# In-place layer-norm application on VectorE and ScalarE, contraction-outer first feed-forward pairs, feed-forward groups of 6, 8 and 8

**Profile.** How to read it: one execution, slowest core, us unless ns; L and a number is a source line. 1 busy time by engine, 2 the same in 40 slices (tenths; PEclk the granted TensorE clock), 3 DMA queues, 4 the chain that set the end, 5 groups by cost and what they waited for, 6 DMA issues and landing times.

```text
span 2213.7 us, 32717 instructions; the slowest of 8 cores (2206.3 to 2213.7 us)
## 1 busy us (share of the span) xinstructions
PE 1983.9 (90%) x11208; PEld 1014.2 (46%) x11208; DVE 958.7 (43%) x1383; ACT 754.9 (34%) x1271; POOL 325.9 (15%) x396
## 2 busy tenths in 40 slices
PE   0699989879997998899989999988999899889994
PEld 0365754334444743344436665433444464334441
DVE  0256653543224535443256665354322543543225
ACT  0266542440115324301156653253011532530115
POOL 1000100220002202200031000022000310220004
PEclk9899999989999999899999999998999999999997
DMA  8746734325435633375342124332443473334432
GB/s 188 166 80 110 144 99 83 54 39 89 79 65 96 164 75 79 62 173 105 58 97 67 30 50 110 70 58 48 76 86 58 103 174 58 67 53 79 78 48 77
DMA packets 58961, 193.44 MB, mean 87 GB/s; under 512 B 6832, under 2 KB 6832, under 8 KB 57520
## 3 DMA queue, kind: packets, MB, share of 16 engines
q0 software_dynamic: 38016, 136.20, 36.3%
q1 hardware_dynamic: 20784, 55.14, 7.4%
HBM read 300.24 MB, written 18.87 MB: 144 GB/s over the span
## 4 chain that ended last, share of the span: by engine, by line
PE 78%; DVE 7%; issue 5%; ACT 4%; DMA 4%; POOL 3%; DVEq 0%; SPq 0%; ACTq 0%; POOLq 0%
PE ps L366 73%; DVE t_t L832 3%; POOL t_t L834 2%; DMA wring<-w_ada 2%; PE ps L803 2%; PE ps L620 1%; PE ps L575 1%; DVE T L848 1%; DMA T<-xT 1%; DVE T L944 1%; ACT L816 1%; DMA bias_t<-bias_tab 1%; ACT st_t L816 0%; DVE st_t L814 0%; DMA outT<-sg_t 0%
## 5 line engine op out<-in xcount | busy, mean ns | idle before, releaser
L366 PE MATMUL ps<-T,wring 128*128 128x512 bf16 x5248 | 1190.4, 385 | 81.8 <-ACT T L845 33.2
L366 PEld LDWEIGHTS ps<-T,wring 128*128 128x128 bf16 x5248 | 518.2, 99 | 723.2 <-issue 124.0
L366 PE MATMUL ps<-hT,wring 128*128 128x512 bf16 x1792 | 420.7, 386 | 19.8 <-ACT hT L448 13.9
L985 ACT ACTIVATE sg_t<-ps 128x512 f32<-128x512 f32 x176 | 104.8, 596 | 672.7 <-PE ps L366 672.6
L986 DVE TENSOR_TENSOR T<-ps,sg_t 128x512 bf16<-128x512 f32 x176 | 121.6, 691 | 462.9 <-PE ps L366 440.6
L944 DVE SCALAR_TENSOR_TENSOR T<-ps,GA,T 128x512 f32<-128x512 f32 x256 | 191.8, 749 | 210.3 <-PE ps L366 209.0
L366 PEld LDWEIGHTS ps<-hT,wring 128*128 128x128 bf16 x1792 | 171.6, 99 | 230.3 <-issue 43.2
L834 POOL TENSOR_TENSOR t_t<-t_t,st_t 128x512 f32<-128x512 f32 x128 | 185.7, 1464 | 243.3 <-DVE t_t L832 243.1
L366 PE MATMUL ps<-wring,hT 128*128 128x256 bf16 x1856 | 218.5, 277 | 2.0 <-ACT u_t L487 1.7
L366 PEld LDWEIGHTS ps<-wring,hT 128*128 128x128 bf16 x1856 | 188.1, 108 | 22.6 <-issue 2.9
L832 DVE TENSOR_TENSOR t_t<-T,st_t 128x512 f32<-128x512 f32 x128 | 157.8, 1256 | 0.0
(11 more groups left out here) (75 smaller groups left out, 1017.6 us busy)
## 6 DMA issues: line engine op xcount, KB each, us to landing
wring<-w_gate POOLq DMA_DIRECT2D x44, 512.0 KB, 6.1
wring<-w_up POOLq DMA_DIRECT2D x44, 512.0 KB, 6.6
T<-xT SPq DMA_DIRECT2D x16, 1024.0 KB, 10.1
T<-xT SPq DMA_DIRECT2D x32, 512.0 KB, 10.9
wring<-w_down POOLq DMA_DIRECT2D x32, 512.0 KB, 7.2
outT<-sg_t SPq DMA_DIRECT2D x64, 256.0 KB, 3.6
wring<-w_ada POOLq DMA_DIRECT2D x24, 512.0 KB, 9.1
wring<-w_pi POOLq DMA_DIRECT2D x16, 512.0 KB, 6.5
```

The source lines that it names most:

```text
L366: fns = [lambda lhsT=lhsT, rhs=rhs, i=i: nc.tensor.matmul(psum[bank][:, cols[0]:cols[1]], lhsT, rhs, start=(i == 0), stop=(i == n - 1)) fo ...
L985: k.op(ACT, lambda: nc.scalar.activation(sg_t[:, si, :], psum[bg][:, :], AF.Silu), reads=[ps_reg[bg]], writes=[r_sg[si]])
```

**Starting point.**

| | before |
|---|---|
| time, median of 3 | 2216.81 us (2216.37 to 2219.59) |
| profiled execution, its own time | 2214.8 us |
| span of its slowest core | 2213.7 us (cores 2206.3 to 2213.7 us) |
| PE busy | 1983.9 us (90%) |
| DVE, ACT, POOL busy | 958.7 us (43%), 754.9 us (34%), 325.9 us (15%) |
| mean granted TensorE clock, slowest core | 0.961 |

**Reference program.**

```python
# merged = sigmoid(ga) * branch_a + sigmoid(gb) * branch_b   (attention and pooling branches)
mixer_out = merged @ w_out[l]                                 # 1024 -> 1024
x = layer_norm(DEEPNORM_ALPHA * x + g1 * mixer_out, ln1_g[l], ln1_b[l])
h2 = x * (1.0 + sc2) + sh2
ffn = (jax.nn.silu(h2 @ w_gate[l]) * (h2 @ w_up[l])) @ w_down[l]   # 1024 -> 2816 -> 1024
x = layer_norm(DEEPNORM_ALPHA * x + g2 * ffn, ln2_g[l], ln2_b[l])
```

**Patch.** The norm is applied in place in `T1`. The mean is copied out of PSUM by ScalarE; per chunk VectorE subtracts the mean and multiplies by the reciprocal deviation, and ScalarE writes `h2` (first norm) or the output tile (second norm), which is stored from `T1`. GpSimd, `t12_t` and `sg_t` have no part in it any more. The gain and bias of the first norm for the residual (`x1_chunks`) follow later, among the feed-forward units of tile 1. The first three gate and up pairs of each tile run as `f1_block`: the contraction chunk is the outer loop, and six PSUM banks are open at once. The feed-forward groups have 6, 8 and 8 hidden chunks in place of 8, 8 and 6, and the loading and modulation of the next sequence's input (`s0_early`) begins after the first group instead of within it. The output stores have eight semaphores in place of four. The removed functions are those of the listing above and are cut here.

```diff
-FGROUPS = ((0, 8), (8, 16), (16, 22))
+FGROUPS = ((0, 6), (6, 14), (14, 22))
-        tl_o = [Tl(k.sem(f"do{i}")) for i in range(4)]
+        tl_o = [Tl(k.sem(f"do{i}")) for i in range(8)]
-        def ln_finish(key, tt):
+        def ln_moments(key, tt):
             bm, bq = stat[key]
             s0, s1 = 1 + 2 * tt, 2 + 2 * tt
+            k.op(ACT, lambda: nc.scalar.copy(st_t[:, s1, :], psum[bm][:, :]), reads=[ps_reg[bm]], writes=[r_st[s1]])
             k.op(ACT, lambda: nc.scalar.activation(st_t[:, 0, :], psum[bm][:, :], AF.Square), reads=[ps_reg[bm]], writes=[r_st[0]])
+
+        def ln_rstd(key, tt):
+            bm, bq = stat[key]
+            s0, s1 = 1 + 2 * tt, 2 + 2 * tt
             k.op(DVE, lambda: nc.vector.tensor_tensor(st_t[:, 0, :], psum[bq][:, :], st_t[:, 0, :], ALU.subtract),
                  reads=[ps_reg[bq], r_st[0]], writes=[r_st[0]])
             k.op(ACT, lambda: nc.scalar.activation(st_t[:, 0, :], st_t[:, 0, :], AF.Ln, bias=eps_t[:, 0:1]),
                  reads=[r_st[0], r_const], writes=[r_st[0]])
             k.op(ACT, lambda: nc.scalar.activation(st_t[:, s0, :], st_t[:, 0, :], AF.Exp, scale=-0.5), reads=[r_st[0]], writes=[r_st[s0]])
-            k.op(DVE, lambda: nc.vector.scalar_tensor_tensor(st_t[:, s1, :], psum[bm][:, :], -1.0, st_t[:, s0, :], ALU.mult, ALU.mult),
-                 reads=[ps_reg[bm], r_st[s0]], writes=[r_st[s1]])
             ps_held[bm] = False
             ps_held[bq] = False

-        tix = [0]
+        def ln_center(m, tt):
+            yoff = m * 1024 + tt * 512
+            yap, yreg = aT1.A(yoff, [[1, 512]]), aT1.R(yoff, 512)
+            k.op(DVE, lambda: nc.vector.tensor_tensor(yap, yap, st_t[:, 2 + 2 * tt, :], ALU.subtract),
+                 reads=yreg + [r_st[2 + 2 * tt]], writes=yreg)
+
+        def ln_scale(m, tt):
+            yoff = m * 1024 + tt * 512
+            yap, yreg = aT1.A(yoff, [[1, 512]]), aT1.R(yoff, 512)
+            k.op(DVE, lambda: nc.vector.tensor_tensor(yap, yap, st_t[:, 1 + 2 * tt, :], ALU.mult),
+                 reads=yreg + [r_st[1 + 2 * tt]], writes=yreg)
+
+        def ln1_chunk(b, m, tt):
+            ln_scale(m, tt)
+            yoff = m * 1024 + tt * 512
+            k.op(ACT, lambda: nc.scalar.activation(
+                h2ap(m, tt), aT1.A(yoff, [[1, 512]]), AF.Identity, bias=sc(B2, m, b), scale=sc(G2, m, b)),
+                reads=aT1.R(yoff, 512) + [r_m2], writes=h2regs(m, tt))
+
+        def ln1_steps(b, tt):
+            cen = [lambda m=m: ln_center(m, tt) for m in range(KC)]
+            fin = [lambda m=m: ln1_chunk(b, m, tt) for m in range(KC)]
+            out = [cen[0]]
+            for m in range(KC):
+                if m + 1 < KC:
+                    out.append(cen[m + 1])
+                out.append(fin[m])
+            return out
+
+        def x1_chunks(tt):
+            def mk(m):
+                def f():
+                    yoff = m * 1024 + tt * 512
+                    yap, yreg = aT1.A(yoff, [[1, 512]]), aT1.R(yoff, 512)
+                    k.op(ACT, lambda: nc.scalar.activation(yap, yap, AF.Identity, bias=prm[:, 1, m:m + 1], scale=prm[:, 0, m:m + 1]),
+                         reads=yreg + [r_const], writes=yreg)
+                return f
+            return [mk(m) for m in range(KC)]
+
+        def ln2_chunks(b, t0, tt):
+            def mk(m):
+                def f():
+                    ln_center(m, tt)
+                    ln_scale(m, tt)
+                    yoff = m * 1024 + tt * 512
+                    yap, yreg = aT1.A(yoff, [[1, 512]]), aT1.R(yoff, 512)
+                    k.op(ACT, lambda: nc.scalar.activation(yap, yap, AF.Identity, bias=prm[:, 3, m:m + 1], scale=prm[:, 2, m:m + 1]),
+                         reads=yreg + [r_const], writes=yreg)
+                    oi = oix[0]
+                    oix[0] = (oi + 1) % 8
+                    k.dma(SP, tl_o[oi], [(outT[b, m * P:(m + 1) * P, t0 + tt * 512:t0 + tt * 512 + 512], yap)], reads=yreg)
+                return f
+            return [mk(m) for m in range(KC)]
+
+        oix = [0]
         six = [0]
...
-        def ln_norm(m, tt):
-            tix[0] = (tix[0] + 1) % 4
-            ti = tix[0]
-            s0, s1 = 1 + 2 * tt, 2 + 2 * tt
...
-        def ln1_units(b, tt):
-            out = [lambda: ln_finish((b, 1, tt), tt)]
...
-        def ln2_units(b, t0, tt):
-            out = [lambda: ln_finish((b, 2, tt), tt)]
...
-                st["n", c] = st.get(("n", c), 0) + 1
-                if st["n", c] == st["need", c]:
...
+                f1_close(fl, tt, st, bg, bu)
             return u
+
+        def f1_close(fl, tt, st, bg, bu):
+            c = fl // 2
+            st["n", c] = st.get(("n", c), 0) + 1
+            if st["n", c] == st["need", c]:
+                wfree(st["g", c])
+                wfree(st["u", c])
+            six[0] = (six[0] + 1) % 4
+            si = six[0]
+            k.op(ACT, lambda: nc.scalar.activation(sg_t[:, si, :], psum[bg][:, :], AF.Silu), reads=[ps_reg[bg]], writes=[r_sg[si]])
+            k.op(DVE, lambda: nc.vector.tensor_tensor(actT_ap(fl, tt * 512, 512), psum[bu][:, :], sg_t[:, si, :], ALU.mult),
+                 reads=[ps_reg[bu], r_sg[si]], writes=actT_regs(fl, tt * 512))
...
+        def f1_block(b, f0, fls, tt, st, pre):
+            banks, slots = [], []
+            for fl in fls:
+                c = fl // 2
+                if ("g", c) not in st:
+                    st["g", c] = wload(wfull(w_gate[(f0 + fl) // 2]))
+                    st["u", c] = wload(wfull(w_up[(f0 + fl) // 2]))
+                for nm in ("g", "u"):
+                    banks.append(new_bank())
+                    slots.append((st[nm, c], ((f0 + fl) % 2) * 128))
+            for kk in range(KC):
+                for f in pre.get(kk, ()):
+                    f()
+                for bk, (sl, fo) in zip(banks, slots):
+                    k.group([lambda bk=bk, sl=sl, fo=fo: nc.tensor.matmul(
+                        psum[bk][:, :], wv(sl, kk, fo, 128), h2ap(kk, tt), start=(kk == 0), stop=(kk == KC - 1))],
+                        reads=[r_w[sl]] + h2regs(kk, tt), writes=[ps_reg[bk]], inc=(kk == KC - 1))
+            for i, fl in enumerate(fls):
+                f1_close(fl, tt, st, banks[2 * i], banks[2 * i + 1])
...
+            last = b == NB - 1 and hf == 1
...
+            ca, cb = ln1_steps(b, 0), ln1_steps(b, 1)
             run(da)
             run(db[:2])
-            bg = ln1_units(b, 0)
-            run(db[2:], bg, 2)
-            while bg:
-                bg.pop(0)()
+            ln_moments((b, 1, 0), 0)
+            db[2]()
+            ln_rstd((b, 1, 0), 0)
+            ca.pop(0)()
+            run(db[3:8], ca, 2)
+            x1 = x1_chunks(0) + x1_chunks(1)
             for fgi, (f0, f1) in enumerate(FGROUPS):
                 nf = f1 - f0
                 st = {("need", c): 4 for c in range(nf // 2)}
                 if fgi == 0:
-                    order = [(fl, 0) for fl in range(6)] + [(fl, 1) for fl in range(6)] + [(fl, tt) for tt in range(2) for fl in range(6, nf)]
+                    f1_block(b, f0, (0, 1, 2), 0, st, {
+                        3: ca + [stats_flush],
+                        5: [lambda: ln_moments((b, 1, 1), 1), lambda: ln_rstd((b, 1, 1), 1)]})
+                    run([f1_unit(b, f0, 3 + i, 0, st) for i in range(3)], cb, 4)
+                    f1_block(b, f0, (0, 1, 2), 1, st, {3: cb})
+                    bg = x1
+                    run([f1_unit(b, f0, 3 + i, 1, st) for i in range(3)], bg, 3)
+                    while len(bg) > 4:
+                        bg.pop(0)()
                 else:
                     order = [(fl + i, tt) for fl in range(0, nf, 2) for tt in range(2) for i in range(2)]
-                units = [f1_unit(b, f0, fl, tt, st) for fl, tt in order]
-                if fgi == 0:
-                    run(units[:1])
-                    stats_flush()
-                    bg = ln1_units(b, 1)
-                    run(units[1:6], bg, 2)
-                    while bg:
-                        bg.pop(0)()
-                    if hf == 1 and b + 1 < NB:
-                        bg = s0_early(b + 1)
-                    run(units[6:], bg, 1)
-                else:
-                    run(units, bg, 1)
+                    run([f1_unit(b, f0, fl, tt, st) for fl, tt in order], bg, 1)
                 slots = {}
                 if fgi < len(FGROUPS) - 1:
                     for m2 in range(4):
                         slots[m2] = wload(down_load(f0, f1, m2))
                         run([f2_unit(b, nf, 2 * m2 + mi, tt, slots, mi == 1 and tt == 1) for mi in range(2) for tt in range(2)], bg, 1)
+                    if fgi == 0 and hf == 1 and b + 1 < NB:
+                        bg = s0_early(b + 1)
                 else:
                     while bg:
                         bg.pop(0)()
+                    bg = ln2_chunks(b, t0, 0)
                     for tt in range(2):
                         for m in range(KC):
```

(39 more changed lines are left out.)

**Outcome.** The kernel now needs 6.6% less time.

The changed kernel takes 2071.04 us (median of 4, 2070.29 to 2071.43), against 2216.85 us for the kernel before beside it: 145.8 us less, a ratio of 0.9339 with a 95% interval of 0.9323 to 0.9356. The forecast was 2131 us, with a range of 2108 to 2160.

The account below looks back on a forecast made before the run. TensorE was taken to bound the kernel nearly everywhere. Savings of 52 us at the first norm, 15 at the second and 19 at the end summed to 86 us, giving 2131 us, range 2108 to 2160.

Parts of the forecast that it names:

- the block as the main mechanism: At the first norm: the contraction-outer block gives TensorE six matmuls (1.3 us) per finished chunk, where a unit needed all eight.
- First norm: Around the first norm of each half: 13 us saved of about 23 us lost, 52 in four halves.
- the statistics chain still costs a few us: At the first norm: the statistics chain still costs a few us, so about 10 us of the 23 stay.
- The 23 us: Around the first norm of a half: TensorE time lost, four times, part as waiting and part as a clock of 0.86.
- Second norm: At the second norm, 12.5 us of idle TensorE in two windows: 5 us saved at each of three boundaries, 15 in all.
- ScalarE's output buffers: At the second norm: these buffers no longer wait for their stores; named with the 5 us saved at each boundary.
- a fuller VectorE: At the second norm: VectorE has more to do, set against the gain from ScalarE's output buffers; no size of its own.
- the six and eight grouping moves no matmul in total: In the feed-forward groups: the new grouping moves no matmul in total; no saving was put on it.
- The end: From the last feed-forward matmuls, read as starting at 2168.3, to the span's end at 2213.7: 25 us instead of 44, 19 saved.
- The forecast of 25 us for the end itself: At the end: eleven chunks at 1.36 us, about 15 us, behind some 9 us of statistics and store.
- The strongest way to a slower kernel: At both norms: VectorE's queue puts chunks ahead of bank-freeing operations, 32 us instead of 23, about 2234 us; slower: chance 0.04.
- the 1.36 that the forecast priced: Per chunk of the norm: two VectorE products at their best, 1.36 us, replacing a GpSimd pace near 1.5 to 1.7 us.

**Why the prediction was wrong.**

The direction was right, and so was the block as the main mechanism. The gains at the two norms were taken at about half of what they were, the one at the end was taken too large, and the time fell 37 us below the lower end of the range.

The main cause of the outcome is that TensorE no longer waits for the whole normalized tile before the first feed-forward matmul. With the contraction-outer block alone undone, the first pairs running one after the other, the kernel took 2140.07 us instead of 2071.04: 69.0 of the 145.8 us, and TensorE's wait for the last chunk of `h2` came back at 56.3 us, against 56.9 in the kernel before. Speed of the engines is not the cause by itself: the old kernel with only GpSimd's addition moved to VectorE ran its passes at 683 and 693 ns and took 2228.22 us, no faster than before.

**First norm: 13 us saved a half, 52 in all.** It was 24.9 a half, 99.7 in all. The step that failed is "the statistics chain still costs a few us, so I expect about 10 us of the 23 to stay". Almost nothing stayed: the last output projections and the first six pairs, 133 matmuls, took 30 us at a clock of 1.00, where before 136 had taken 53 us at 0.86. The chain does take its time, 5.0 us from the copy of the mean at 424.5 us to the reciprocal deviation at 429.5, but it runs beside output projections that keep TensorE until 435.4 us, and for the second tile it runs under the block. The timelines of ScalarE and TensorE in the changed kernel (start, us, what):

```profile
424.53 0.57 ACT L813 COPY st_t<-ps 128x512 f32<-128x512 f32 x1
428.85 0.63 ACT L823 ACTIVATE st_t<-st_t 128x512 f32<-128x512 f32 x1
...
433.48 1.89 PE L366 MATMUL ps<-T,wring 128*128 128x512 bf16 x8
435.64 4.05 PE L1022 MATMUL ps<-T,wring 128*128 128x512 bf16 x18
```

A cost was charged to the path that the new order had put beside work.

The block accounts for most of the 24.9 us: undone alone it cost 16 to 18 us a half at this place. Another 7.3 us a half went, before, among the last output projections, where TensorE waited 2.6 us for a PSUM bank held by the statistics and 1.6 to 3.0 us for ScalarE's casts that feed the sums, with the half clock behind. With the mean left in PSUM 1.9 of them came back. What took away the rest, some 5 us a half or 20 in all, stays open: no run put two chunks back behind each output projection, or `h2` back on VectorE, or the residual's gain and bias back to their old place.

The clock went with it. The 23 us held a part for a clock of 0.86, and part of that was kept in the forecast's remainder. In the trace before, 26 stretches at the half clock add up to 174 us of the span, and TensorE was busy for 98 of them; after, 8 stretches, 51 us, 23 busy. If a matmul at half clock takes twice its time, as 13 in 5 us against 25 in 5 us show, the difference is (98 - 23) / 2, an estimate of some 38 us of the whole gain. No run separates it from the waits that come before it. With the block alone undone TensorE was busy for 50 us at the half clock; the same estimate gives 14 us, which with the 56.3 us of waits makes 70, about the 69.0 that it cost.

**Second norm: 5 us saved at each of three boundaries.** It was 11.3 at each, once the 6.5 us of matmuls that the new grouping brings into this stage are counted. The step that failed is the cause with its size: the forecast named ScalarE's output buffers, which no longer wait for their stores, as the gain, and feared a fuller VectorE. No run put the buffers back; in the kernel before, ScalarE waited 7.6 us for these stores in all. What the runs show is three other things. With two chunks placed behind each of the last down projections, instead of one behind every second, the kernel lost 17.3 us, and the sums waited for ScalarE's casts again (14.7 us). With the mean left in PSUM until the end of the statistics it lost 25.9 us over both norms. With GpSimd subtracting the mean it lost 28.6 us, some 23 of them behind the second norm, where VectorE products of up to 10.4 us delay the pooling stage. The sentence that "the six and eight grouping moves no matmul in total" is true and misses that the longer last steps give VectorE and ScalarE time, but that is small: with the groups put back to 8, 8 and 6 the kernel took 2077.72 us, 6.7 more.

**The end: 19 us saved, from 44 to 25.** It was 2.2 us behind the last residual sum, and 11.2 from the start of the last group on. This step was a wrong reading. The row of the chain of waits at 2168.28 us was taken for the last feed-forward matmuls; it is only where the chain leaves TensorE. The timeline of the kernel before goes on (start, us, what, idle time before it):

```profile
2176.93 2.72 PE L366 MATMUL ps<-T,wring 128*128 128x512 bf16 x6 [3.47 <-DVE st_t L819]
...
2182.15 1.46 PE L366 MATMUL ps<-T,wring 128*128 128x512 bf16 x6
```

The last of them end at 2183.6 us, 30.1 us before the end, not 44; after the change it is 24.3 (2045.6 to 2069.9). The forecast of 25 us for the end itself was right, and for its reason: eleven chunks took 15.5 us there, 1.40 each, beside 8.8 us of statistics and store. The starting point was not.

The strongest way to a slower kernel, VectorE's queue holding back the operations that free the banks, did not come up: the largest of these waits after the change, for the activation that frees a bank of the block, is 1.0 us, four times in the kernel. In sum: 86 us forecast, 143.7 us found between the spans, 47.7 more at the first norm (99.7 for 52), 18.8 more at the three boundaries (33.8 for 15), 7.8 less at the end (11.2 for 19), and 1.0 us lost elsewhere.

**What to carry to other kernels.**

When matmuls consume a tensor that another engine finishes chunk by chunk, make the chunk the outer loop over several open PSUM banks: here six matmuls a chunk, 1.3 us, covered VectorE's 1.2 us, and undoing that alone cost 69 us. Making the producer faster without changing the order gave nothing, since TensorE still waited for the last chunk. Undoing the parts of a change one at a time can add up to its gain and still miss a part; a table by stage shows what no run brought back. Before charging a chain of small operations to the path, look at which matmuls run beside it, and before reading "the last matmul" off a chain of waits, look at the engine's own timeline.

**What the runs showed of the hardware.**

A wait of TensorE is paid twice. After the wait of 8.3 us that ends at 477.6 us in the kernel before, the windows view (PE first, clock behind the engines) shows the granted clock at 0.50, the 1.2 GHz level, and then at 1.00:

```profile
478.00:483.00 5.00, 5.00 (x13) 1.76 (x12) 0.00 (x0) 0.60 (x1) 0.00 (x0) 0.50 0.00 0
490.00:495.00 5.00, 5.00 (x25) 2.25 (x23) 1.19 (x2) 0.60 (x1) 0.66 (x2) 1.00 1.05 166
```

GpSimd can hold up VectorE for several of its own instructions. With GpSimd subtracting the mean, VectorE's products of two operands in SBUF took 682 ns in the median with no subtraction beside them and 1748 ns with one; one that began as GpSimd began eight subtractions back to back took 10.38 us and ended 0.55 us after the last of them. VectorE's residual sums, which read one operand from PSUM, took at most 752 ns beside GpSimd and 753 without. The Trainium skill, page "GPSIMD Engine Reference", section "1. Specifications", says that GpSimd's SBUF interface is shared with VectorE and that VectorE instructions with two SBUF inputs contend for it. The traces agree: 1748 ns against 682 with two such inputs, no difference with one.

Back to back, VectorE's passes start 0.60 us apart although each is recorded with 0.68, as the timeline of the changed kernel shows, so that under the block a chunk costs it 1.2 us and not the 1.36 that the forecast priced. At the end of the kernel, where a product follows the subtraction of its own chunk, it starts 0.79 us behind it, and chunks follow each other at 1.40 us:

```profile
461.63 0.68 DVE L836 TENSOR_TENSOR T<-T,st_t 128x512 f32<-128x512 f32 x1
462.23 0.68 DVE L830 TENSOR_TENSOR T<-T,st_t 128x512 f32<-128x512 f32 x1
462.83 0.68 DVE L836 TENSOR_TENSOR T<-T,st_t 128x512 f32<-128x512 f32 x1
...
2054.11 0.68 DVE L830 TENSOR_TENSOR T<-T,st_t 128x512 f32<-128x512 f32 x1
2054.90 0.69 DVE L836 TENSOR_TENSOR T<-T,st_t 128x512 f32<-128x512 f32 x1
2055.51 0.68 DVE L830 TENSOR_TENSOR T<-T,st_t 128x512 f32<-128x512 f32 x1
```
